# Other due times for the dense expert product, for the copies of its low sums and for the finish of three blocks

## The chip, the core and the metric

The kernel runs on one core of a Trainium2 chip. The metric is the device time of one execution in microseconds (us). TensorE (PE), VectorE (DVE), ScalarE (ACT), GpSimd (POOL) and SyncE (SP) each work through a program of their own in order, and wait for each other by semaphores.

## What is computed

One step of a one-layer decoder trunk in fp32 for 512 prompt rows and 32 sample rows, with D = 2048. Adaptive norms, window attention, a spatial gating unit and an output projection come first. Then each row picks 16 experts for each of 8 heads out of 16384, by a product of two sets of 128 keys, and the expert layer is

```
u    = expert_u[idx]                                  # 128 rows of 2048 for each token
act  = gelu(einsum('thkd,td->thk', u, hb))            # a dot of each with the token
coef = gate * act
out  = einsum('thk,thkd->td', coef, expert_v[idx])    # weighted sum of 128 rows of expert_v
```

The result is gated, added to the rows of before the expert layer, and normed.

## The kernel before

Rows lie in five blocks: four of 128 prompt rows (0 to 3) and one of 32 sample rows (4, called SB). The sample rows are spread over 128 partitions four slots at a time, so they have 32 slots and not 128. The slots of all blocks make one stream, s = 0 to 543: 0 to 127 is block 0, 128 to 255 block 1, 256 to 383 block 2, 384 to 511 block 3, and 512 to 543 the sample rows.

For each s GpSimd gathers 128 rows of expert_u (1 MB) into one of four u slots (L2425), and VectorE multiplies and sums them with the tokens (L2156, "dot", semaphore u_done). After eight of them ScalarE takes the gelu (L1386), and VectorE makes the coefficients (L2058). GpSimd gathers the next u row when a slot is free, that is, when the dot of four places earlier is done.

**The sum over expert_v is done in two ways.** For block 3 and the sample rows ("gathered", slots 384 to 543) GpSimd gathers the v rows too, 24 places behind (LAG), and VectorE adds them up (L2074, L2076, "add"). For blocks 0 to 2 ("dense") the whole of expert_v is read and multiplied on TensorE by a matrix of coefficients. The matrix is built from the slots in *quads* of four tokens, 32 to a block: VectorE makes one-hot rows of the keys (L2047), ScalarE scales them by the coefficient (L1405), TensorE multiplies the two (L1005) and ScalarE copies the result out (L1416) and, after each eighth quad, stores it to memory (dense_coefs). There are two one-hot buffers, and two banks. Ahead of a block's quads TensorE transposes gates and keys (L996), when the block's last coefficient is there, ScalarE copies that (L1395), and only then can VectorE make the first one-hot.

**Tiles.** The dense product has 384 tiles of expert_v, 128 rows by 1024 columns (512 KB) each. Tiles 0 to 127 (N_LOW) are the low half of the columns for blocks 0 and 1, so they need nothing of block 2. Tiles 128 to 383 (high) are pairs: the low half again for block 2 alone, then the high half for all three blocks. In the trace a low tile is 8 matmul records of L1013, and a high pair is 4 and 12. SyncE loads tiles into a ring of six (V_DENSE) as TensorE frees them, and the coefficients of four key rows (a chunk, 512 KB for low tiles and 768 KB for high ones) into a ring of three. The first high chunk waits for the last store of block 2's coefficients.

**The order of the work** on TensorE, ScalarE and VectorE is written as side programs. Each yields a due time, in units of s, before each piece of its work, and `Side.upto(s)` puts in all pieces that are due, smallest due time first:

```
        while self.due and min(d[:2] for d in self.due)[0] <= t:
            t0, i, p = min(self.due, key=lambda d: d[:2])
```

VectorE and ScalarE call it after the work of each s, TensorE once with everything, so that on TensorE the due times set the order alone. The times that matter here, worked out: `t_quad(1, QUADS)` is 287.8; block 2 (`C_FROM[2]` = 390.5) has its transposes on TensorE due at 390.9, and its quads from 391.5 in steps of 0.4; `t_quad(2, QUADS)` is 404.3. Low tile m is due at 290.8 + 1.2 m, tile 127 at 443.2, and all high tiles follow in one piece.

`reload` on ScalarE waits at T_LOW for the last low tile and for u_done of 256, and copies the low sums of blocks 0 and 1 from PSUM into the token buffers (L1429, semaphore low_free), before high tile 129 may write the banks. T_KEPT and T_SAMPLE stay as they are.

`end_high` finishes blocks 0 to 2. On VectorE, at T_HIGH + b, it gates the sums and adds the rows of before the layer (L2085, L2086), at T_HIGH + 3.5 it makes the means and at T_HIGH + 5 it scales (L2101); ScalarE has the squares and roots (L1450, L1455) at T_HIGH + 0.5 and later, and the stores. Its first step on VectorE is

```
                    if b == 0:
                        dv.wait_ge(tile_used, len(TILES))
                        dv.wait_ge(kept_loaded, 32)
                        dv.wait_ge(x1_back, 48)
```

where x1_back is the reload of those rows by SyncE, issued after the last tile is used. The last dot is at s = 543, the last add at s = 567.

Of the kernel before, what the change touches and what calls it, by code (L numbers as in the profile page):

```python
# [126 lines left out]
QUADS = P // 4  # L127
# [7 lines left out]
N_LOW = len(TILES)  # L135
# [92 lines left out]
C_FROM = [131.0, 258.0, 390.5]  # L228
# [3 lines left out]
def t_quad(b, q):  # L232
    return C_FROM[b] + 1.0 + C_STEP[b] * q


def t_tile(m):
    if m < N_LOW:
        return t_quad(1, QUADS) + 3.0 + 1.2 * m
    return t_tile(N_LOW - 1) + 0.1


T_LOW = 421
T_HIGH = 565
T_KEPT = 434
T_SAMPLE = 499

# [33 lines left out]
def trunk_step(nc, x_prompt, x_sample, cache_k, cache_v, c_prompt, c_sample, w_ada, b_ada, g_norm1, w_in,  # L280
# [3 lines left out]
    with ctx:  # L284
# [12 lines left out]
        def at(offset, *shape, rows=P):  # L297

            n = math.prod(shape)
            assert offset + n <= WORDS  # L300
            v = arena[0:rows, offset:offset + n]
            if len(shape) == 2:
                v = v.rearrange("p (a b) -> p a b", b=shape[1])
            if len(shape) == 3:
                v = v.rearrange("p (a b c) -> p a b c", b=shape[1], c=shape[2])
            return v
# [252 lines left out]
        def _(pe):  # L559
# [462 lines left out]
            def dense():  # L1022
                for m in range(N_LOW):
                    yield t_tile(m)
                    if m == 0:
                        pe.wait_ge(scb_copied, 6 * PH)
                        pe.wait_ge(qry_copied, 4 * PH - 2)
                    tile_loaded(m)
                    for b in TILES[m][2]:
                        ins = tile_of_block(m, b)  # L1030
                    ins.then_inc(tile_used, 1)
                yield t_tile(N_LOW)
                pe.wait_ge(quad_taken, QUADS * DENSE)
                for m in range(N_LOW, len(TILES)):
                    tile_loaded(m)
                    for b in TILES[m][2]:
                        if m == N_LOW + 1 and b < 2:
                            pe.wait_ge(low_free, b + 1)
                        ins = tile_of_block(m, b)
                    ins.then_inc(tile_used, 1)  # L1040
# [17 lines left out]
        def _(act):  # L1058
# [364 lines left out]
            def reload():  # L1423
                yield T_LOW
                act.wait_ge(u_done, 2 * SLOTS)
                act.wait_ge(tile_used, N_LOW)
                for b in range(2):
                    sums = ps[:, BANK[0, b]:BANK[0, b] + 2, :].rearrange("p a n -> p (a n)")
                    A.copy(h2[b][:, 0:HALF], sums).then_inc(low_free, 1)  # L1429
                yield T_KEPT  # L1430
                act.wait_ge(idx_ready, heads_of(2, PH))
                act.wait_ge(idx_ready, heads_of(3, PH))
                act.dma_start(gate2_kept, mod_dram[0, 5 * D:6 * D].partition_broadcast(P)).then_inc(kept_loaded, 16)
                act.dma_start(gfin_kept, g_final.partition_broadcast(P)).then_inc(kept_loaded, 16)
                yield T_SAMPLE
                act.wait_ge(gate_done, heads_of(SB, PH))
                for q in range(4):
                    r = slice(NS * q, NS * q + NS)
                    act.dma_start(idx_rep[r, :], idx_all[0:NS, SB, r]).then_inc(slot_rep, 16)
                    act.dma_start(gate_rep[r, :], gate_all[0:NS, SB, r]).then_inc(slot_rep, 16)  # L1440
                row = mod_dram[1, 5 * D:6 * D]
                act.dma_start(gate2_kept_s, bass.AP(row.tensor, row.offset, [[6 * D, DECB], [0, DECT], [1, D]])).then_inc(kept_s_loaded, 16)
# [4 lines left out]
            def square(b, i, junk):  # L1447
                c = (66 + b, (90, 91)[b == SB])[i] if b >= DENSE else 66 + b
                cols = halves(b)[i] if b >= DENSE else slice(0, D)
                A.activation(junk, h2[b][0:ROWS[b], cols], ACT.Square, accum_out=stat[0:ROWS[b], c:c + 1]).then_inc(fin_sq[b // DENSE], 1)  # L1450

            def root(b):
                act.wait_ge(fin_ms[b // DENSE], b % DENSE + 1)
                s1 = stat[0:ROWS[b], 66 + b:67 + b]
                A.activation(s1, s1, ACT.Sqrt).then_inc(fin_rt[b // DENSE], 1)  # L1455
# [28 lines left out]
            def end_high():  # L1484
                for b in range(DENSE):
                    yield T_HIGH + b + 0.5
                    act.wait_ge(fin_x[0], 2 * (b + 1))
                    if b >= 2:
                        act.wait_ge(fin_sq[0], b - 1)
                    square(b, 0, at(CB0 + D * (DENSE + b % 2), D))  # L1490
                yield T_HIGH + 4.0
                for b in range(DENSE):
                    root(b)
                yield T_HIGH + 6.0
                for b in range(DENSE):
# [19 lines left out]
        def _(dv):  # L1515
# [562 lines left out]
            def end_block(b):  # L2078
                for half in range(2):
                    cols = slice(half * HALF, (half + 1) * HALF)  # L2080
                    sums = ps[:, BANK[half, b]:BANK[half, b] + 2, :].rearrange("p a n -> p (a n)")
                    if half == 0 and b < 2:
                        sums = h2[b][:, cols]
                        dv.wait_ge(low_free, b + 1)
                    link(V.tensor_tensor(sums, sums, gate2_kept[:, cols], ALU.mult))  # L2085
                    V.tensor_tensor(h2[b][:, cols], x1_dense[b][:, cols], sums, ALU.add).then_inc(fin_x[0], 1)  # L2086

            def mean(b):
                ms = stat[0:ROWS[b], 66 + b:67 + b]
                dv.wait_ge(fin_sq[b // DENSE], b + 1 if b < DENSE else 2 * (b - DENSE + 1))  # L2090
                if b >= DENSE:
                    other = 91 if b == SB else 90
                    link(V.tensor_tensor(ms, ms, stat[0:ROWS[b], other:other + 1], ALU.add))
                V.tensor_scalar(ms, ms, 1.0 / D, EPS, ALU.mult, ALU.add).then_inc(fin_ms[b // DENSE], 1)
# [32 lines left out]
            def end_high():  # L2127
                for b in range(DENSE):
                    yield T_HIGH + b
                    if b == 0:  # L2130
# [3 lines left out]
                    end_block(b)  # L2134
                yield T_HIGH + 3.5
                for b in range(DENSE):
                    mean(b)
                yield T_HIGH + 5.0
                for b in range(DENSE):
# [343 lines left out]
```

## Time and profile before

| what | value |
|---|---|
| median of 3 runs | 3850.18 us (3850.08 to 3855.12) |
| the profiled execution | 3850.18 us, span 3848.4 us |
| mean granted TensorE clock | 0.898 |
| HBM read | 1328.24 MB |
| dots on VectorE (L2156) | 544, 2290 ns each |
| matmul records of the dense product (L1013) | 3072 |
| chain that ended last | PE 47%, DMA 33%, DVE 13% |

Times are counted from the span's start. The span is what the profiler saw of the execution, whose own time is 1.8 us longer. A record of a matmul has a modelled end, so that the time of many is best read from the starts of the first and the last.

### The profile page before, as it was taken

Reading aid. Unit: us, or ns where it says so; the run is one execution under the profiler, and the core shown is the slowest. Engines: PE = TensorE matmul, PEld = TensorE weight load, DVE = VectorE, ACT = ScalarE, POOL = GpSimd, SP = SyncE. Lnnn points to the kernel's source line nnn. Section 1 sums busy time; section 2 is a strip of 40 time slices with the busy share of each in tenths; the row PEclk is TensorE's granted clock in tenths of the full one; section 3 lists DMA queues with packets and bytes.
Section 4 is the critical chain, followed back from the end, with each engine's and each line's share of the span. In section 5 each row is a group of like instructions: output and inputs, shape, how many; then the busy total and the mean of one; then the engine's idle time right before and its main releaser. Section 6 shows DMA issues by size and latency. Waiting matters only on the chain.

```text
span 3848.4 us, 28805 instructions
## 1 busy us (share of the span) xinstructions
PE 3147.8 (82%) x9975; PEld 1833.9 (48%) x9975; DVE 2353.9 (61%) x3568; ACT 574.3 (15%) x1367; POOL 928.5 (24%) x779
## 2 busy tenths in 40 slices
PE   4999997979995577796877888896888888988894
PEld 1333443833342444344655555564555555555562
DVE  3110215889976844467977677766577776656633
ACT  1000201121112445311341000320000000000001
POOL 3000001233343411243213232122222222222310
PEclk8999998989997689897977899898989899999997
DMA  9999556889997899988979999899999999999982
GB/s 312 397 360 369 211 186 241 342 321 409 386 357 312 289 412 412 382 318 328 353 266 370 417 416 416 332 342 417 417 416 416 416 416 416 416 417 416 412 309 98
DMA packets 333043, 1369.99 MB, mean 356 GB/s; under 512 B 28393, under 2 KB 77545, under 8 KB 224505
## 3 DMA queue, kind: packets, MB, share of 16 engines
q0 software_dynamic: 106912, 749.72, 48.8%
q1 hardware_dynamic: 173434, 578.15, 39.2%
q10 hardware_dynamic: 52552, 40.27, 3.2%
q8 instruction: 81, 1.33, 0.1%
q14 instruction: 64, 0.52, 0.0%
HBM read 1328.24 MB, written 38.96 MB: 355 GB/s over the span
## 4 chain that ended last, share of the span: by engine, by line
PE 47%; DMA 33%; DVE 13%; issue 3%; ACT 2%; SPq 1%; POOL 0%; DVEq 0%; ACTq 0%; POOLq 0%
DMA arena<-in_expert_v_dram 22%; PE ps L1013 20%; PE ps L609 7%; DVE arena L2156 5%; PE ps L818 4%; PE ps L768 3%; DMA arena<-in_cache_k_dram 3%; PE ps L700 3%; PE ps L567 2%; DMA arena<-in_w_in_dram 2%; DMA arena<-in_expert_u_dram,arena 2%; DMA arena<-in_w_ada_dram 2%; PE ps L597 2%; PE ps L1005 1%; DVE arena L2047 1%
## 5 line engine op out<-in xcount | busy, mean ns | idle before, releaser
L1013 PE MATMUL ps<-arena 128*128 128x512 f32 x3072 | 1454.0, 635 | 240.7 <-DMA arena<-in_expert_v_dram 198.7
L2156 DVE CUSTOM_DVE_ANT_0 arena<-arena 128x2048 f32<-128x2048 f32 x544 | 1242.0, 2290 | 345.8 <-DMA arena<-in_expert_u_dram,arena 341.0
L1013 PEld LDWEIGHTS ps<-arena 128*128 128x128 f32 x3072 | 945.6, 311 | 741.8 <-issue 427.5
L2425 POOL DMA_INDIRECT arena<-in_expert_u_dram,arena x544 | 724.4, 1332 | 1750.2 <-DVE arena L2156 1572.6
L2076 DVE SCALAR_TENSOR_TENSOR arena<-arena 128x2048 f32<-128x2048 f32 x158 | 371.8, 2353 | 232.3 <-issue 195.2
L818 PE MATMUL ps<-arena 128*128 128x512 f32 x896 | 408.9, 610 | 0.4 <-DVE arena L2007 0.2
L567 PE MATMUL ps<-arena 128*128 128x128 f32 (+3 forms) x954 | 157.6, 318 | 171.4 <-DMA arena<-in_cache_k_dram 49.7
L609 PE MATMUL ps<-arena 128*128 128x512 f32 x640 | 291.0, 608 | 7.9 <-DMA arena<-in_w_in_dram 7.9
L818 PEld LDWEIGHTS ps<-arena 128*128 128x128 f32 x896 | 169.4, 194 | 245.6 <-issue 238.2
L2425 POOL DMA_INDIRECT arena<-in_expert_v_dram,arena x160 | 161.1, 1007 | 482.1 <-DVE arena L2076 419.8
L567 PEld LDWEIGHTS ps<-arena 128*128 128x128 f32 (+3 forms) x954 | 127.6, 168 | 238.6 <-issue 82.0
L1386 ACT ACTIVATE arena<-arena 128x8 f32<-128x8 f32 x68 | 14.4, 211 | 1380.0 <-DVE arena L2156 1379.9
L768 PE MATMUL ps<-arena 128*128 128x288 f32 (+1 forms) x896 | 216.3, 403 | 2.0 <-DMA arena<-in_w_query_dram 1.1
L1005 PE MATMUL ps<-arena 128*128 128x128 f32 x768 | 129.4, 325 | 102.7 <-ACT arena L1405 102.7
L609 PEld LDWEIGHTS ps<-arena 128*128 128x128 f32 x640 | 120.9, 194 | 174.5 <-issue 174.4
L768 PEld LDWEIGHTS ps<-arena 128*128 128x128 f32 x896 | 173.4, 195 | 40.4 <-issue 2.7
L1005 PEld LDWEIGHTS ps<-arena 128*128 128x128 f32 x768 | 117.0, 230 | 136.6 <-ACT arena L1405 119.9
L1068 ACT ACTIVATE arena<-ps 128x512 f32<-128x512 f32 (+5 forms) x255 | 127.7, 535 | 316.8 <-PE ps L567 300.8
L1405 ACT ACTIVATE arena<-arena 128x128 f32<-128x128 f32 x384 | 122.4, 390 | 174.1 <-DVE arena L2047 173.6
L597 PE MATMUL ps<-arena 128*32 128x512 f32 x768 | 107.8, 673 | 48.5 <-DMA arena<-in_w_ada_dram 44.0
L2047 DVE TENSOR_TENSOR arena<-arena 128x1024 f32<-128x1024 f32 x96 | 116.3, 1221 | 48.6 <-PE ps L1005 40.4
L1647 DVE TENSOR_TENSOR arena<-ps,arena 128x512 f32<-128x512 f32 x6 | 4.1, 690 | 222.1 <-PE ps L597 222.1
(246 smaller groups left out, 1752.6 us busy)
## 6 DMA issues: line engine op xcount, KB each, us to landing
arena<-in_expert_v_dram SPq DMA_DIRECT2D x384, 512.0 KB
arena<-in_w_ada_dram SPq DMA_DIRECT2D x96, 1024.0 KB, 10.8
arena<-in_w_in_dram SPq DMA_DIRECT2D x80, 1024.0 KB, 8.8
arena<-in_w_query_dram SPq DMA_DIRECT2D x36, 1024.0 KB
arena<-in_w_out_dram SPq DMA_DIRECT2D x32, 1024.0 KB, 5.1
dense_coefs<-arena ACTq DMA_DIRECT2D x12, 2048.0 KB, 14.8
arena<-in_cache_k_dram SPq DMA_DIRECT2D x24, 1024.0 KB
arena<-in_cache_v_dram SPq DMA_DIRECT2D x24, 1024.0 KB
```

The costliest lines, as they stand in the source:

```text
L567: ins = TT(ps[0:cols, bank, at_col:at_col + rows], src, ident[0:rows, 0:rows])
L597: ins = MM(ps[QUAD * j:QUAD * j + QUAD, 4, :], c_t[:, k, :], w[:, j, :], start=(k == 0), stop=(k == KD - 1))
L609: ins = MM(ps[:, banks[b], :], h_ta[:, 4 * q + k, b * P:(b + 1) * P], w[:, k, :], start=(q + k == 0), stop=(q + k == 6))
L768: ins = MM(ps[:, 2 + o, 0:n], w[:, k, o * P:(o + 1) * P], lhs[:, 4 * q + k, 0:n], start=(q + k == 0), stop=(q + k == 6))
L818: ins = MM(ps[:, b, :], lhs[:, 4 * q + k, cols_b(b)], w[:, k, :], start=(q + k == 0), stop=(q + k == 6))
L1005: ins = MM(ps[:, n % 2, i * P:(i + 1) * P], one_hot[n % 2][:, 1, i * P:(i + 1) * P], one_hot[n % 2][:, 0, i * P:(i + 1) * P], start=True, ...
L1013: ins = MM(ps[:, BANK[half, b] + c, :], weights, dense_v[m % V_DENSE][:, c * NC:(c + 1) * NC], start=(m == FIRST_TILE[half, b]), stop=(m = ...
L1068: turn_taken(A.activation(dst, src, func), key)
L2047: V.tensor_tensor(one_hot[n % 2].rearrange("p i (t n) -> p i t n", n=P), iota_key.unsqueeze(1).unsqueeze(1).broadcast_to(wide), slot_t[:, ...
L2076: V.scalar_tensor_tensor(out=acc, in0=value, scalar=scale, in1=acc, op0=ALU.mult, op1=ALU.add).then_inc(add_done, 1)
L2156: V.tensor_tensor_reduce(out=u_slot[s % RING], in0=u_slot[s % RING], in1=h2[b], scale=1.0, scalar=0.0, op0=ALU.mult, op1=ALU.add, accum_ou ...
L2425: nc.gpsimd.indirect_dma_start(out=slot, out_offset=None, in_=table, in_offset=bass.IndirectOffsetOnAxis(ap=idx, axis=0),).then_inc(loaded ...
```

## The change

The low tiles get another spacing (0.7945 in place of 1.2), the high ones a due time after the quads of block 2 (407.3 in place of 443.3), T_LOW goes from 421 to 405.8, and T_HIGH from 565 to 520. Nothing else is edited.

```diff
--- before.py
+++ after.py
@@ -235,12 +235,12 @@
 
 def t_tile(m):
     if m < N_LOW:
-        return t_quad(1, QUADS) + 3.0 + 1.2 * m
-    return t_tile(N_LOW - 1) + 0.1
-
-
-T_LOW = 421
-T_HIGH = 565
+        return t_quad(1, QUADS) + 3.0 + (C_FROM[2] - t_quad(1, QUADS) - 1.0) * m / N_LOW
+    return t_quad(2, QUADS) + 3.0
+
+
+T_LOW = t_quad(2, QUADS) + 1.5
+T_HIGH = 520
 T_KEPT = 434
 T_SAMPLE = 499
```

## Rows read from the trace of the kernel before

**Rows 1.** The page, section 2: GB/s moved in 40 slices of 96.2 us.

```profile
GB/s 312 397 360 369 211 186 241 342 321 409 386 357 312 289 412 412 382 318 328 353 266 370 417 416 416 332 342 417 417 416 416 416 416 416 416 417 416 412 309 98
```

**Rows 2.** Busy time by stretch; last: granted clock, DMA share, GB/s.

```profile
core 0: us, PE busy (x) PEld busy (x) DVE busy (x) ACT busy (x) POOL busy (x), PEclk, DMA share, GB/s
2060.00:2438.00 378.00, 328.80 (x671) 206.76 (x672) 277.54 (x455) 19.99 (x37) 110.60 (x99) 0.91 1.02 416
2438.00:2541.00 103.00, 80.36 (x351) 60.28 (x350) 77.25 (x109) 59.80 (x166) 14.34 (x12) 0.92 0.85 297
...
2691.00:3446.00 755.00, 650.31 (x1382) 425.96 (x1383) 514.71 (x621) 22.95 (x42) 194.91 (x192) 0.92 1.02 416
...
3706.00:3789.00 83.00, 82.55 (x193) 58.75 (x191) 2.35 (x1) 0.00 (x0) 0.00 (x0) 1.00 0.45 152
```

**Rows 3.** DMA queues and issues, 2691 to 3446 us: packets, MB, share.

```profile
q0 software_dynamic: 27894, 203.12, 65.2%
q1 hardware_dynamic: 27886, 107.50, 35.2%
...
arena<-dense_coefs SPq DMA_DIRECT2D x21, 768.0 KB
```

**Rows 4.** Chain of waits, 3600 us to the end: start, us, what.

```profile
3692.04 96.53 PE ps L1013 x220
...
3817.55 3.60 PE ps L1053 x4
...
3830.45 2.35 DVE arena L2101
```

**Rows 5.** Line L2156 (dots), before 2438 us and from 3437 us on.

```profile
L2156 DVE CUSTOM_DVE_ANT_0 arena<-arena x393: 2269/2291/2343, 634.6 to 2433.4; 128x2048 f32<-128x2048 f32 x197
...
L2156 DVE CUSTOM_DVE_ANT_0 arena<-arena x24: 2282/2293/2293, 3436.1 to 3616.1; 128x2048 f32<-128x2048 f32 x24
```

**Rows 6.** Line L1013 (dense product): before 2438.5, from 3443, from 3574 us.

```profile
L1013 PE MATMUL ps<-arena x672: 592/592/1214, 2059.8 to 2438.0; 128*128 128x512 f32 x168
...
L1013 PE MATMUL ps<-arena x668: 592/592/1214, 3444.8 to 3788.0; 128*128 128x512 f32 x167
...
L1013 PE MATMUL ps<-arena x424: 592/592/1212, 3573.5 to 3788.0; 128*128 128x512 f32 x142
```

**Rows 7.** Timelines of VectorE and of ScalarE, block 2's start.

```profile
2439.48 2.36 DVE L2047 TENSOR_TENSOR arena<-arena 128x1024 f32<-128x1024 f32 x2 [3.70 <-ACT arena L1395]
...
2438.97 0.48 ACT L1395 COPY arena<-ps 128x384 f32<-128x384 f32 x1 [6.76 <-PE ps L996]
```

**Rows 8.** Chain of waits, 2540 to 2760 us.

```profile
2540.47 44.77 PE ps L1013 x104
...
2668.69 22.70 DMA arena<-dense_coefs
```

**Rows 9.** Groups by line, 2438 to 2541 us: busy, mean ns, idle before.

```profile
L2047 DVE TENSOR_TENSOR arena<-arena 128x1024 f32<-128x1024 f32 x32 | 38.2, 1221 | 27.4 <-PE ps L1005 23.5 <-ACT arena L1395 3.7
```

**Rows 10.** Chain of waits, after the quads of block 1.

```profile
2038.26 14.03 DMA dense_coefs<-arena
...
2052.35 7.18 DMA arena<-dense_coefs
```

**Rows 11.** Timeline of ScalarE around the copies of the low sums.

```profile
2672.09 1.93 ACT L1429 COPY arena<-ps 128x1024 f32<-128x1024 f32 x2 [55.68 <-PE ps L1013]
...
2677.54 0.21 ACT L1386 ACTIVATE arena<-arena 128x8 f32<-128x8 f32 x1 [0.60 <-DVE arena L2156]
```

**Rows 12.** Timeline of VectorE: last steady add, the end.

```profile
3706.56 2.35 DVE L2076 SCALAR_TENSOR_TENSOR arena<-arena 128x2048 f32<-128x2048 f32 x1 [1.40 <-DMA arena<-in_expert_v_dram,arena]
3798.41 1.23 DVE L2085 TENSOR_TENSOR arena<-arena 128x1024 f32<-128x1024 f32 x1 [89.50 <-DMA arena<-x_mid]
...
3803.21 2.35 DVE L2076 SCALAR_TENSOR_TENSOR arena<-arena 128x2048 f32<-128x2048 f32 x1
3805.47 1.22 DVE L2085 TENSOR_TENSOR arena<-arena 128x1024 f32<-128x1024 f32 x1
```

## The prediction

> **What bounds the kernel now.** I read the page first, for the bytes moved in 40 slices [rows 1]: they stand near 416 GB/s from the 23rd slice on, with a dip in slices 26 and 27 and a fall in the last two. That is the expert stage, so I cut it by its events with the view by stretches [rows 2]: 2060 to 2438 us (low tiles, first part), 2438 to 2541 (coefficient quads of block 2 with some low tiles between them), then the other low tiles, from 2691 on the high tiles beside the gather stream, and the end. The reader should see that DMA is full at 416 GB/s in the first and the third row shown, 297 in the second, and that in the last (3706 to 3789) it moves 152 GB/s while TensorE is busy for 82.55 of 83 us. So two workers share one DMA: the gather stream (u and v rows for VectorE, queue q0) and the tile loads (q1). While both run, q0 takes 203.12 MB and q1 107.50 MB of 755 us [rows 3], about two to one. In these 755 us GpSimd issued 192 gathers, one each 3.9 us, and TensorE did 1382 records [rows 2], 16 to a pair of high tiles, a pair each 8.7 us. When the gathers are over, TensorE is the limit: 220 records in 96.53 us, 0.439 us each [rows 4], 7.0 us for the 16 records of a pair. The two workers end at about the same time. That is the state that the change disturbs.
>
> Next I placed VectorE's stream against PE's order. 393 dots (s = 0 to 392) start before 2438 [rows 5], and TensorE had done 672 records of the dense product by then, eight to a low tile: 84 tiles [rows 6]. By the old due times (290.8 + 1.2 m) exactly tiles 0 to 83 are due before block 2's transposes at 390.9. Both meet at 2438: VectorE's timeline shows its first one-hot (L2047) idle for 3.70 us, released by ScalarE's copy (L1395), which itself waited 6.76 us on the transposes (L996) [rows 7]. So VectorE, after s = 392, can do nothing until TensorE reaches the transposes in its order. They meet within 4 us now.
>
> **First part: tiles at 0.7945 instead of 1.2.** Nothing differs before 2438.6 on any engine: the same tiles wait on the same loads. Then TensorE's order puts the transposes behind tile 125 (290.8 + 0.7945 x 125 = 390.1; tile 126 is 390.91), so 42 more low tiles come first. VectorE's wait at L2047 grows by them. Queued behind it are all dots, adds and the choices; GpSimd's gathers stop when four u slots are full, ScalarE's copy waits too. The tiles then have the DMA alone, and TensorE goes at its own pace: 104 records in 44.77 us [rows 8] is 0.4305 each, and 0.439 at the end [rows 4]. 42 x 8 = 336 records by these are 145 to 147 us; with 2 or 3 us for the first ones, whose loads still share with four gathers, 148. The transposes come at 2587.
>
> Then the 32 quads. Today they take 102 us (2438.6 to 2540.5) with 11 tiles between them. With only tiles 126 and 127 left among them, the floor is VectorE, busy 77.25 of the 103 us [rows 2], mostly 32 one-hots and 14 dots; the ceiling is today's 102. Of VectorE's waits 27.4 us stand before L2047, 23.5 of them for quads on TensorE [rows 9], which mostly sat behind a tile; a few must stay, as the handshake one-hot, scale, quad has two buffers only. I take 85, so the quads end at 2672 instead of 2540.5: **the gather stream is 131 us late** from here on. The last store and the first chunk of high coefficients then stand in line, 14.03 and 7.18 us in the same place after block 1 [rows 10], so high tiles start at about 2695, against 2691.5 now, where the chunk's load began at 2668.69 and took 22.70 [rows 8]. The 42 low tiles pulled ahead have won TensorE nothing: it only did them while the gathers stood still.
>
> **T_LOW, 421 to 405.8.** It moves ScalarE's two copies of the low sums. They now wait 55.68 us for tile 127 with the gelus behind them; yet the next gelu (2677.54) waited 0.60 us for its own dot [rows 11], so none was late. In the new place tile 127 is done long before. Worth nothing either way.
>
> **Second part: T_HIGH, 565 to 520.** This puts the finish of blocks 0 to 2 on VectorE after s = 520 and not behind the last dot. It begins with a wait for all 384 tiles and for the reload of the mid rows, which SyncE issues after them. Behind it stand 23 dots (s = 521 to 543) and 47 adds. VectorE passes that place at about 3443 now (the dot of s = 520 is the first of the last 24 and starts at 3436.1 [rows 5]; coefficients and an add follow it), so at 3574 after. Which records has TensorE left then? Today 424 start from 3573.5 on [rows 6]; being 3.5 us late adds 7: 431. With the gathers stopped they take 0.439 each: 189 us. TensorE ends at 3763, **25 us earlier than its 3788.6**, because the end of its work no longer shares the DMA. VectorE goes on 9.8 us later (3788.6 to 3798.4 now [rows 4, 12]): 3773. It was held for 199 us.
>
> What is left for VectorE: 23 dots at 2.30, 47 adds at 2.27 (their pitch back to back, 3803.21 to 3805.47 [rows 12]; dots alike), three times the four operations of a block's end at 4.8 us (3798.41 to 3803.21), three scalings at 2.5 with their small ones [rows 4], block 3's own end at 7 and some 2 for small ones: 53 + 107 + 14.4 + 7.4 + 7 + 2 = 190 us. The DMA side: 70 gathers of 1.049 MB, 8 of them landed in the slots, 62 x 1.049 MB / 416 GB/s = 156 us if the gathers alone fill the DMA, and 62 x 3.75 = 233 us if they keep the pace of the adds today (2.35 and 1.40 of waiting [rows 12]). The row of full DMA is nearer, as nothing else loads; I take 200 for both together (floor 190, ceiling 245). Then the sample rows: from the fold of the sample sums (3817.55 [rows 4]) to 3848.4 is 31 us; the three scalings inside are gone, but the squares on ScalarE now show, so 26. Sum: 3773 + 200 + 26 = 3999 in the span. The profiled execution took 3850.18 for a span of 3848.4, and is itself the median: 1.8 more, **4001**.
>
> The page of the Trainium skill "DMA: Bandwidth & Descriptors", section Specifications, gives about 358 GB/s as the HBM limit of one core. The trace differs: 416 GB/s held for 755 us [rows 2], nearly all of it reads. By the page's figure the 62 gathers would be an estimated 182 us, still under the 190 of VectorE.
>
> **Rivals.** (a) The second hold costs nothing: all tiles are done by s = 520. Then the last steady add ends at 3709 + 131 = 3840, the rest of today's end (3798.4 to 3848.4) follows, and some 10 us are won as the tiles finish first: 3880, or 3882 as a time. Against it: 424 records lie behind 3573.5 in the trace, and it would take all of them to be gone. (b) The first hold costs nothing, as when 126 tiles were done when VectorE gets to s = 392. Then the second one starts at 3443 with 668 records [rows 6]: 293 us, 3736, and 3746 + 200 + 26 + 2 = 3974. Against it: 84 tiles at 2438, and the 3.70 us that VectorE waits already. It shows that the second hold alone is dear. (c) The other side: bytes alone decide. The engines' hold only turns the gathers' share over to the tiles, the same bytes pass at 416 GB/s and the dip of 2438 to 2541 fills: 103 x (1 - 297/416) = 29 us less, 3821. This decides if TensorE takes a low tile with its coefficients (0.655 MB: 512 KB and a quarter of a chunk of 512 KB) in under 1.57 us, and a pair of high ones (1.25 MB, with a quarter of 768 KB [rows 3]) in under 3.0. It takes 3.44 and 7.0, and 3706 to 3789 shows the result, 152 GB/s. The page "DMA: Bandwidth & Descriptors", section Queues, rings and completion order, says that each DMA engine goes round the queues which have work, packet by packet; alone it would speak for (c), since an empty gather queue leaves everything to the tiles. The trace agrees with the rule (27,894 packets of q0, 27,886 of q1 [rows 3]), yet what is left over finds no taker there. (d) That the edit does nothing is out: the order of programs comes from these numbers alone.
>
> **How the numbers follow.** Both holds as described: 0.86; (a) 0.05, (b) 0.05, (c) 0.03; something else, mostly slower, 0.01. Bounds of the main case: quads 77 and VectorE's rest 190 give 8 + 10 us less (each us of quads moves the end by about one), 3983; quads 102 and 245 give 17 + 45 more, 4063. I take 3950 to 4060, which takes in (b) and leaves (a) and (c) out. A measurement of this kernel can tell about 0.2%, 7.7 us, from no change. Only (c) is faster: 0.03; between, 0.01; slower, 0.96.
>
> **What the changed profile would show.** VectorE idle for about 150 us before a one-hot at 2436 to 2590, released by ScalarE's L1395 copy, with GpSimd waiting on L2156; DMA in that stretch near 190 GB/s instead of 297 to 416; high tiles from about 2695, not earlier; no long wait before the L1429 copies; VectorE idle again for about 200 us from 3574, released by the load of the mid rows; the last record of the dense product near 3763; then dots and adds almost back to back for some 200 us, with nothing on TensorE. If VectorE's first idle time is short, the meeting at 2438 was misread; if the second is, the tile count at s = 520 was. If both are there and the time is still near 3850, the sum after 3763 is wrong: the gathers had been further on.

## The result, and the profile after

Slower: 3989.15 us median (3984.95 to 3992.59, 4 runs) against 3850.13 us for the kernel before in the same measurement (3835.31 to 3855.12). The ratio is 1.0367, 95% interval [1.0337, 1.0397]; forecast were 4001 us and a range of 3950 to 4060. The profiled execution took 3985.69 us, its span 3983.9.

Busy time by stretch, after; columns as in [rows 2]:

```profile
2436.00:2587.00 151.00, 147.21 (x341) 104.45 (x342) 1.37 (x3) 0.48 (x1) 0.95 (x1) 0.99 0.60 212
2587.00:2677.00 90.00, 55.64 (x271) 48.27 (x270) 75.31 (x107) 58.69 (x164) 14.49 (x12) 0.72 0.68 222
...
2691.00:3571.00 880.00, 761.87 (x1622) 499.66 (x1623) 596.15 (x719) 26.25 (x48) 230.77 (x229) 0.92 1.02 416
3571.00:3761.00 190.00, 185.92 (x428) 131.30 (x426) 3.90 (x4) 0.00 (x0) 1.89 (x2) 0.98 0.56 198
...
3771.00:3875.00 104.00, 0.00 (x0) 0.00 (x0) 103.25 (x77) 12.96 (x18) 65.46 (x34) 0.50 0.83 333
3875.00:3965.00 90.00, 0.38 (x1) 0.18 (x2) 84.24 (x47) 3.18 (x5) 62.94 (x29) 0.50 0.96 387
3965.00:3984.00 19.00, 6.87 (x8) 0.89 (x6) 7.76 (x9) 2.50 (x5) 0.00 (x0) 0.50 0.06 14
```

The first row is the first hold: VectorE busy for 1.37 of 151 us, DMA at 212 GB/s. The second is the quads, still far below 416 GB/s. The third is the shared stretch, which looks as before. The fourth is the second hold, VectorE busy for 3.90 of 190 us and DMA at 198 GB/s. The next two have an idle TensorE, as the stream goes on alone, and the last is the end of the sample rows.

Timeline of VectorE and then of ScalarE, after, answering to [rows 7] and [rows 12]:

```profile
2587.03 2.36 DVE L2047 TENSOR_TENSOR arena<-arena 128x1024 f32<-128x1024 f32 x2 [149.66 <-ACT arena L1395]
```

```profile
2586.52 0.48 ACT L1395 COPY arena<-ps 128x384 f32<-128x384 f32 x1 [152.75 <-PE ps L996]
```

```profile
3573.97 2.35 DVE L2076 SCALAR_TENSOR_TENSOR arena<-arena 128x2048 f32<-128x2048 f32 x1 [1.43 <-issue]
3771.26 1.23 DVE L2085 TENSOR_TENSOR arena<-arena 128x1024 f32<-128x1024 f32 x1 [194.94 <-DMA arena<-x_mid]
```

The first one-hot of block 2 was idle for 149.66 us where it was 3.70, released by the same copy. The finish of block 0 was idle for 194.94 us, released by the reload of the mid rows.

Chain of waits, after, in both holds (answers to [rows 4] and [rows 8]), and line L1013 from 3571 us on (answers to [rows 6]):

```profile
2443.51 142.64 PE ps L1013 x328
```

```profile
3581.63 179.67 PE ps L1013 x412
3762.16 8.91 DMA arena<-x_mid
```

```profile
L1013 PE MATMUL ps<-arena x428: 592/592/1213, 3570.5 to 3760.7; 128*128 128x512 f32 x143
```

328 and 412 records in a row, at 0.435 and 0.436 us: in both holds TensorE sets the pace. From 3571 on, 428 records were left; before, 424 from 3574 on. So the dense product had hardly moved ahead, while the stream was 134 us late: the dot of s = 520 starts at 3570.16 and not 3436.1 [rows 5].

### The profile page after: what moved, and what is told of

Its sections match the earlier page's. It is cut to its first block, busy times and chain, and to the rows that moved or that the text cites. A ratio compares the mean times of both kernels' runs of the same rounds, so it can differ in the third digit from the quotient of the medians.

```text
span 3983.9 us, 28807 instructions
## 1 busy us (share of the span) xinstructions
PE 3130.4 (79%) x9975; PEld 1846.3 (46%) x9975; DVE 2351.0 (59%) x3568; ACT 576.4 (14%) x1369; POOL 987.7 (25%) x779
## 4 chain that ended last, share of the span: by engine, by line
PE 48%; DMA 30%; DVE 13%; issue 4%; ACT 2%; POOL 1%; SPq 1%; DVEq 0%; ACTq 0%; POOLq 0%
PE ps L1013 22%; DMA arena<-in_expert_v_dram 18%; PE ps L609 7%; DVE arena L2156 5%; PE ps L818 4%; PE ps L768 4%; DMA arena<-in_cache_k_dram 3%; PE ps L700 3%; PE ps L567 2%; DMA arena<-in_expert_u_dram,arena 2%; DMA arena<-in_w_ada_dram 2%; DMA arena<-in_w_in_dram 2%; PE ps L597 2%; PE ps L1005 1%; DVE arena L2076 1%
## 5 line engine op out<-in xcount | busy, mean ns | idle before, releaser
L1013 PE MATMUL ps<-arena 128*128 128x512 f32 x3072 | 1422.0, 624 | 217.4 <-DMA arena<-in_expert_v_dram 180.4
L2156 DVE CUSTOM_DVE_ANT_0 arena<-arena 128x2048 f32<-128x2048 f32 x544 | 1241.7, 2289 | 319.1 <-DMA arena<-in_expert_u_dram,arena 313.9
L1013 PEld LDWEIGHTS ps<-arena 128*128 128x128 f32 x3072 | 945.3, 310 | 692.1 <-issue 366.0
L2425 POOL DMA_INDIRECT arena<-in_expert_u_dram,arena x544 | 743.4, 1366 | 2067.5 <-DVE arena L2156 1877.6
L818 PE MATMUL ps<-arena 128*128 128x512 f32 x896 | 406.6, 607 | 0.4 <-DVE arena L2007 0.2
L609 PE MATMUL ps<-arena 128*128 128x512 f32 x640 | 290.1, 607 | 10.2 <-DMA arena<-in_w_in_dram 10.2
L2425 POOL DMA_INDIRECT arena<-in_expert_v_dram,arena x160 | 201.4, 1259 | 362.4 <-DVE arena L2076 304.7
L1005 PE MATMUL ps<-arena 128*128 128x128 f32 x768 | 141.5, 346 | 112.9 <-ACT arena L1405 112.8
L2047 DVE TENSOR_TENSOR arena<-arena 128x1024 f32<-128x1024 f32 x96 | 116.6, 1220 | 185.7 <-ACT arena L1395 157.1
```

Of the source, the lines that this page charges most:

```text
L609: ins = MM(ps[:, banks[b], :], h_ta[:, 4 * q + k, b * P:(b + 1) * P], w[:, k, :], start=(q + k == 0), stop=(q + k == 6))
L818: ins = MM(ps[:, b, :], lhs[:, 4 * q + k, cols_b(b)], w[:, k, :], start=(q + k == 0), stop=(q + k == 6))
L1005: ins = MM(ps[:, n % 2, i * P:(i + 1) * P], one_hot[n % 2][:, 1, i * P:(i + 1) * P], one_hot[n % 2][:, 0, i * P:(i + 1) * P], start=True, ...
L1013: ins = MM(ps[:, BANK[half, b] + c, :], weights, dense_v[m % V_DENSE][:, c * NC:(c + 1) * NC], start=(m == FIRST_TILE[half, b]), stop=(m = ...
L2156: V.tensor_tensor_reduce(out=u_slot[s % RING], in0=u_slot[s % RING], in1=h2[b], scale=1.0, scalar=0.0, op0=ALU.mult, op1=ALU.add, accum_ou ...
L2425: nc.gpsimd.indirect_dma_start(out=slot, out_offset=None, in_=table, in_offset=bass.IndirectOffsetOnAxis(ap=idx, axis=0),).then_inc(loaded ...
```

## The experiments

Each kernel is compared with the kernel before on the same chip, whose median in the four groups of runs was 3851 to 3857 us.

### One part at a time

**Tiles and T_LOW alone.** The changed kernel with

```diff
-T_HIGH = 520
+T_HIGH = 565
```

> The first part alone: new tile due times and T_LOW, T_HIGH back at 565. My theory (two holds that add up, the first one 150 us long): VectorE's idle of 150 us before block 2's first one-hot stays, no idle at s = 520, the gather stream 134 us late to its end; tiles and stream now end close together near 3800 to 3840; 3880 us, between 3865 and 3900. Rival A (the finish placed at s = 520 costs nothing, the first hold all): 3989 as with both. Rival B (the first hold costs nothing since the DMA's bytes decide): 3850.

Measured 3886.99 us (3881.98 to 3901.32), ratio 1.0078 [1.0056, 1.0101]. The first hold is there, and VectorE does not wait ahead of the finish:

```profile
2603.76 2.36 DVE L2047 TENSOR_TENSOR arena<-arena 128x1024 f32<-128x1024 f32 x2 [148.13 <-ACT arena L1395]
```

In its profiled execution (3901.32 us, the longest of the four) the tiles end at 3813.6 and the last steady add at 3850: before, the tiles ended 80 us behind the last steady add, now they end 36 us ahead of it, and the 83 us in which TensorE worked alone [rows 2] are gone. This is what keeps a hold of 148 us down to a loss of 30.

**T_HIGH alone.** The kernel before with

```diff
-T_HIGH = 565
+T_HIGH = 520
```

> T_HIGH = 520 alone, tiles as before. My theory: VectorE idle from 3443 while 668 records of the dense product are done at 0.439 us, TensorE ends at 3736, VectorE goes on at 3746 and needs the 193 + 19 us which it needed after its second hold in the changed kernel: 3960 us, between 3945 and 3975. Rival A (the first hold is all of the loss): 3850. Rival C (costs of the two holds are independent and add up to the measured 139 us): 3850 + 139 - 30 = 3959 only if the first part alone gives 3880, so this run and the one before are to be read together: by my theory they overlap, and the two losses (30 and 110) come out as their sum only by chance.

Measured 3958.04 us (3946.78 to 3967.58), ratio 1.0268 [1.0235, 1.0301]. Its chain and VectorE's timeline:

```profile
3441.49 289.62 PE ps L1013 x668
3731.96 8.90 DMA arena<-x_mid
```

```profile
3741.06 1.23 DVE L2085 TENSOR_TENSOR arena<-arena 128x1024 f32<-128x1024 f32 x1 [306.81 <-DMA arena<-x_mid]
```

668 records at 0.434 us, the number that [rows 6] gives for 3443, and an idle VectorE for 306.81 us. TensorE ends 57 us earlier than before, and the kernel is 2.7% slower, since 23 dots and 47 adds stand behind the wait. So rival A of both expectations (one part costs nothing) falls. The losses of the parts, 30 and 101 us, sum to nearly the 139 of both. These runs alone do not rule out that the two costs are simply added (rival C). The traces give the first hold a reason of its own each time. Without the second hold it moves the end of the stream; with it, it moves the end of the tiles, from 3732 us (this run) to 3761. Both moves come to some 30 us here, and half of the first hold, below, costs nothing.

**T_LOW left where it was.** The changed kernel with

```diff
-T_LOW = t_quad(2, QUADS) + 1.5
+T_LOW = 421
```

> The changed kernel with T_LOW back at 421. The prediction called T_LOW free either way. Theory now: that holds for the old tile order alone; in the new one high tile 129 is due right after the quads and waits for ScalarE's two copies, which then stand at s = 421. TensorE would be idle from 2695 to about 2755 (15 places of the stream at some 4.9 us each without tiles beside them), the stream gains some 40 us there and the second hold then begins with some 190 records more: near 4030 us, between 4010 and 4045. Rival (T_LOW is free here too): 3989, and no TensorE idle there.

Measured 4015.77 us (4007.03 to 4033.56), ratio 1.0426 [1.0388, 1.0464]; some 27 us above the changed kernel, or 20 when each is set against the kernel before of its own measurement. TensorE, timeline:

```profile
2690.37 3.77 PE L1013 MATMUL ps<-arena 128*128 128x512 f32 x4 [13.65 <-issue]
2737.10 8.40 PE L1013 MATMUL ps<-arena 128*128 128x512 f32 x12 [42.97 <-ACT arena L1429]
```

TensorE stands for 42.97 us for the copies of L1429. I had expected about 60 of idle time and 41 of loss. In the profiled executions the tiles end at 3790 and not 3761. So moving T_LOW is worth 20 to 28 us in the new order of tiles. In the old order no run moves it alone, but the trace of the kernel before speaks against a move for nothing. ScalarE's timeline, before:

```profile
2616.20 0.21 ACT L1386 ACTIVATE arena<-arena 128x8 f32<-128x8 f32 x1 [65.68 <-DVE arena L2156]
```

At 405.8 the copies would stand ahead of this gelu and of the one before it (2547.39), and in this trace tile 127 let them start at 2672.09 only [rows 11].

### The size of the holds

**Half of the first part.** The kernel before with

```diff
-        return t_quad(1, QUADS) + 3.0 + 1.2 * m
+        return t_quad(1, QUADS) + 3.0 + 0.9577 * m
...
-T_LOW = 421
+T_LOW = 410
```

> Half of the first part: spacing 0.9577, so 105 low tiles and not 84 stand ahead of the transposes, T_LOW 410, T_HIGH 565. My theory: VectorE held 21 x 3.45 = 73 us longer, stream 76 us late, high tiles from about 2666 and not 2691 us, as the tiles behind the quads are fewer. The end is the later of two: stream 3709 + 76 = 3785, tiles 2666 + 2048/1.83 = 3785. They end together, then today's last 50 us: 3837, between 3825 and 3850, so slightly faster than before although VectorE is held for 76 us. Rival (each us of hold costs its share, 30 us for 131): about 3870.

Measured 3835.06 us (3827.96 to 3847.24, 10 runs), ratio 0.9961 [0.9946, 0.9976]: faster, with VectorE held for 79 us. Timeline of VectorE, ahead of the quads and ahead of the finish:

```profile
2517.67 2.36 DVE L2047 TENSOR_TENSOR arena<-arena 128x1024 f32<-128x1024 f32 x2 [79.07 <-ACT arena L1395]
```

```profile
3785.58 1.23 DVE L2085 TENSOR_TENSOR arena<-arena 128x1024 f32<-128x1024 f32 x1 [2.99 <-DMA arena<-x_mid]
```

The finish, which waits for the reload of the mid rows behind the last tile, was idle for 2.99 us only: stream and tiles end together. The rival, by which each us of hold has its price, gave 3870. The loss is no product of the hold's length; it is by how much the later of the two workers is moved.

**The second hold behind the last dot.** The kernel before with T_HIGH = 544 in place of 565.

> The kernel before with T_HIGH = 544, just behind the last dot. My theory (the second hold costs what stands behind it in VectorE's order): the hold begins at about 3622 with 344 records left, TensorE ends at 3771 and VectorE goes on at 3781; behind it only 23 adds and the finish, 76 us, and 19 for the sample rows: 3878 us, between 3865 and 3890. With T_HIGH = 520 it was 3958. Rival (any place before the tiles' end costs alike, since VectorE is held until then): 3958.

Measured 3885.54 us (3878.36 to 3894.94), ratio 1.0085 [1.0057, 1.0112]. VectorE was idle for 163.8 us ahead of the finish, and then had 81 us of work where it had 193 with T_HIGH = 520. The rival, by which any place ahead of the tiles' end costs alike, gave 3958. The price of the wait is what stands behind it.

### What splits the DMA

**One load for a pair of high tiles**, on the kernel before: both are the two halves of the same rows of expert_v, so that 8 KB of a row are moved at once in place of 4 KB.

```diff
+                if m >= N_LOW:
+                    if m % 2 == 0:
+                        sp.wait_ge(tile_used, m + 1 - V_DENSE + 1)
+                        sp.dma_start(at(VD0 + HALF * (m % V_DENSE), D), v_rows[i * NKEY:(i + 1) * NKEY, :]).then_inc(dv_loaded[m % V_DENSE], 16)
+                    return
...
-                pe.wait_ge(dv_loaded[m % V_DENSE], 16 * (m // V_DENSE + 1))
+                if m < N_LOW or m % 2 == 0:
+                    pe.wait_ge(dv_loaded[m % V_DENSE], 16 * (m // V_DENSE + 1))
```

> The kernel before, with each pair of high tiles loaded as one DMA of 128 rows by 8 KB and not as two of 128 rows by 4 KB. Tests what splits the DMA between gathers and tiles. Theory (each DMA engine takes packets of both queues in turn, so bytes split by packet size): tile loads get up to half, high pairs run at TensorE's 7.0 us and not at 8.7, one place of the stream takes 8.8 us in place of 7.75; dense product ends near 3600, then the stream goes on alone at some 2.6 to 2.9 us a gather to about 3765, total 3815 us, between 3795 and 3835. Rival (packets are cut to the same size whatever the row, or the split is set by how much each ring has in flight): two to one stays, 3850 us.

Measured 3796.07 us (3789.56 to 3811.73), ratio 0.985 [0.9815, 0.9886]: faster. Queues of the same stretch as [rows 3], and its busy time:

```profile
q0 software_dynamic: 24616, 179.28, 57.3%
q1 hardware_dynamic: 19547, 134.80, 43.0%
```

```profile
2691.00:3446.00 755.00, 740.97 (x1715) 529.09 (x1716) 461.89 (x588) 23.80 (x42) 175.84 (x171) 0.99 1.01 420
```

The ring still holds 3 MB of tiles, in three loads and not six, so the bytes in flight are no more than before. q1 went from 107.50 to 134.80 MB, q0 from 203.12 to 179.28, and TensorE did 1715 records and not 1382; it is busy for 741 of 755 us. Then the tiles end at 3589 and the stream goes on alone at 414 GB/s. The rival (two to one stays) falls. The page of the Trainium skill "DMA: Bandwidth & Descriptors", section Queues, rings and completion order, has the engines go round the queues packet by packet, and the trace agrees: the numbers of packets in [rows 3] are equal, and the queue with the larger ones (7.3 beside 3.9 KB) got the larger part of the bytes. With pair loads the packets have 7.3 and 6.9 KB, and q1 has fewer of them than q0 (19,547 and 24,616): TensorE, which frees the slots, is then near its own limit.

**Pair loads with T_HIGH = 528.**

> Pair loads (8 KB rows, 3796 us) and T_HIGH = 528. There the tiles end at 3591 and VectorE gets to s = 528 at about 3608, so the finish finds everything ready: no hold. Theory: the finish of blocks 0 to 2 moves from behind the last add into a stretch where VectorE is busy for 89% and waits for gathers otherwise; the last 50 us become 19, and 8 to 15 us of the finish show in the stretch: 3778 us, between 3765 and 3790. Rival (an early finish is bad in itself, as it delays the adds): 3796 or above.

Measured 3789.34 us (3773.28 to 3798.41) in the first group, which could not be told from 3796. So both were measured again, side by side on one chip.

> The pair loads once more, with more rounds, to stand beside the next two on the same chip: 3796 us, between 3785 and 3810, as in its first measurement.

> Pair loads and T_HIGH = 528 once more. Theory: an early finish with no hold gains the 8 to 18 us which its first profile showed (3779.5 against 3799.2 us of span), so the ratio to pair loads alone is 0.995 to 0.998. Rival (it gains nothing that can be told): same median within 0.1%.

Measured 3790.98 us (3788.04 to 3794.3), ratio 0.9847 [0.9827, 0.9867], for pair loads alone and 3779.15 us (3771.03 to 3780.8), ratio 0.981 [0.9792, 0.9828], with T_HIGH = 528. The second is **the fastest kernel of this study, 71 us below the kernel before**. VectorE did not wait ahead of its finish. The same kind of edit as in the change, with the tiles done before VectorE comes to it, gains some 12 us; the two ranges of this measurement do not overlap.

**The changed kernel with pair loads.**

> The changed kernel with pair loads. Theory: the first hold stays (150 us) and the stream is 134 us late, but the tiles end at 3591 and VectorE is at s = 520 only at about 3640, so the second hold is gone, nothing is idle there. At 3591 the stream has some 15 places more before it than in the kernel with pair loads alone, at 5.2 us each: 3796 + 78 - 15 = 3859 us, between 3840 and 3880. Rival (the second hold is of fixed size): 3990 - 60 = 3930 or more.

Measured 3865.08 us (3853.25 to 3876.0, 10 runs), ratio 1.0039 [1.002, 1.0057]. The first hold is as long as ever, the second is not there (the edit for pair loads adds a line, so that L2047, L1395 and L2085 are L2048, L1396 and L2086 here):

```profile
2586.64 2.36 DVE L2048 TENSOR_TENSOR arena<-arena 128x1024 f32<-128x1024 f32 x2 [149.64 <-ACT arena L1396]
```

```profile
3647.14 1.22 DVE L2086 TENSOR_TENSOR arena<-arena 128x1024 f32<-128x1024 f32 x1
```

The second line has no idle time. So the place s = 520 is not wrong in itself; it is wrong by the tiles that are left when VectorE gets there.

**No low tile between the quads**, with pair loads and T_HIGH = 528:

```diff
-        return t_quad(1, QUADS) + 3.0 + 1.2 * m
+        return t_quad(1, QUADS) + 3.0 + 1.2 * m + (14.5 if m >= 84 else 0.0)
...
-T_LOW = 421
+T_LOW = 432
```

> Pair loads, T_HIGH = 528, and low tiles 84 to 127 due 14.5 later, so that none stands between block 2's quads; T_LOW 432. The opposite of the first part of the change. Theory: with pair loads the stream ends last and TensorE has 150 us to spare, so what counts is that VectorE is through with the quads sooner: 88 instead of 102 us; high tiles start some 40 us later, which costs nothing. 3788 - 12 = 3775 us, between 3762 and 3790. Rival (the later start of the high tiles puts TensorE last again): 3800 or more.

Measured 3805.47 us (3800.17 to 3816.11), ratio 0.9891 [0.9874, 0.9909]: 26 us slower than without the edit, outside what I had expected, and by size what the rival gave (3800 or more). The quads were over sooner, but the tiles ended at 3606 and not 3575, and VectorE met them:

```profile
3617.99 1.23 DVE L2086 TENSOR_TENSOR arena<-arena 128x1024 f32<-128x1024 f32 x1 [27.70 <-DMA arena<-x_mid]
```

I had left out that T_HIGH = 528 depends on the tiles' end. With T_HIGH = 535 in it:

> The last kernel with T_HIGH = 535 in place of 528, so that VectorE comes to the finish after the tiles' end. Theory: the 27.7 us for which VectorE was held there are gone; what stays is the gain of the shorter quads: 3805 - 28 = 3777, or a few us less, between 3762 and 3785, at least level with 3779. Rival (what made that kernel slow is the late start of the high tiles, not the hold): 3800.

Measured 3791.44 us (3781.22 to 3798.64), ratio 0.9845 [0.982, 0.987], above the range that I gave. The hold is gone and 14 us came back, not 28. Against 3779 the shorter quads have gained nothing. The stream is ahead at first: the dot of s = 408 starts at 2530.1 where it was 2546.5 with pair loads and T_HIGH = 528, that of s = 520 at 3519.3 where it was 3540.4. But the tiles are behind: they end at 3602 and not 3575. From 2437 to 3640 us both kernels move the same bytes, at 405 and 404 GB/s, and from 2600 to 3610 the DMA is full in both, at 419. At 3640 VectorE has 122 and 121 us of work left. So with pair loads it is the DMA that bounds this part, and the lead of the stream was taken from the tiles. My expectation for the shorter quads had left that out. (The median of this kernel lies 10 us above the execution that was profiled, whose span was 3779.5.)

## Why the prediction was right

**The meeting at 2438** held: the profiles are alike until there. **The first hold**: said were transposes at 2587; ScalarE's copy behind them starts at 2586.52. **The quads** took from 2587 to 2677.4, 90 us for a predicted 85 with bounds of 77 and 102. **The store and the first chunk** behind them took 13.5 us where I had 23, and the two misses nearly cancel: high tiles start at 2690.9 for 2695. **The stream's delay** was 134 us at s = 520 for 131. With 42 tiles pulled ahead, the high tiles won 0.6 us on before. **The second hold**: from 3576.3 for 3574, TensorE's end at 3761.3 for 3763, VectorE on at 3771.3 for 3773. The experiments with one part each show that both holds are real and that rivals (a) and (b), at 3882 and 3974, came near what the parts do alone, 3887 and 3958, (b) with VectorE's rest and the end sized too long, as in the sum.

**What was off in size.** VectorE's rest (3771.3 to 3964.6) took 193 us where I took 200. My floor was nearly all of it: VectorE is busy for 187.5 of 194 us. Of the two paces that I weighed for the gathers, 416 GB/s and that of today's adds, the first could have been taken with more weight: alone, the gathers reach it.

```profile
GB/s 0 0 238 194 277 155 326 365 361 427 424 392 427 427 421 419 419 421 422 419 419 419 421 421 419 429 419 338 422 419 422 419 304 417 399 402 405 407 397 96
...
q0 software_dynamic: 8928, 65.02, 83.4%
```

The first row is in 40 slices of 4.9 us. Over the two stretches of the table it is 333 and 387 GB/s, with the stores of blocks 0 to 2 beside them. The end of the sample rows took 19.3 us and not 26. I had carried over the last 10.6 us of the trace before (3837.8 to 3848.4), in which the DMA still moves the stores of blocks 0 to 2, at 322 GB/s; in the changed kernel these were long done, the stretch takes 5.7 us (3978.2 to 3983.9), and the DMA moves 46 GB/s. These two terms are 14 of the 15 us between 3999 and the span. The range's upper end, 4060, was also 3 us below the ceiling of its own sum, 4063, which the result did not come near.

**What was wrong beside the sum.** The step on T_LOW said "Worth nothing either way". Left at 421 in the new order it costs 20 to 28 us, as TensorE's high tile 129 is due much earlier and needs the copies. I had asked only who waits behind ScalarE in the old order, and not who waits for the copies in the new one. In the old order the move would have put the copies ahead of two gelus. The forecast did not suffer, by luck and not by reasoning: the change moves T_LOW and the order of the tiles together.

**Rival (c)**, bytes alone, was rightly small: in the holds the DMA moved 212 and 198 GB/s, since TensorE took a low tile in 3.5 us and a pair of high ones in 7.0, and no faster (0.435 and 0.436 us for a record). By the rule of the Trainium skill named in the prediction ("DMA: Bandwidth & Descriptors", Queues, rings and completion order) the share of the gathers was free for the tiles. The trace agrees, and shows how much of it they took: a pair went from 8.7 to 7.0 us, and the rest of the 416 GB/s was used by nothing.

## What to carry to other kernels

Where due times only set an order, find for both engines the moment at which they pass the piece that is moved, by counting records up to it; the hold is then what stands between, at the pace of the engine that works alone. The price of a wait is what stands behind it on its engine and can only start then, not how long it lasts: a hold of 148 us cost 30 with slack on one side, one of 79 us gained 15, and one wait of 307 us cost 101. When two workers share one full DMA, what one of them wins is taken from the other as long as both run, as in the last experiment. When they end apart, shift the share (here by the size of the rows that are moved at once) before the order.

## What was not expected of the hardware

Gathers with next to nothing beside them run at the highest rate that the shared stretches show: in the changed kernel, up to 420 GB/s and more in parts of 3771 to 3965 us, and 414 over 100 us with pair loads (38.5 of 41.4 MB of it by the gathers' queue), above the 358 GB/s for HBM that the page "DMA: Bandwidth & Descriptors" of the Trainium skill states under Specifications, where it is half of what a pair of cores shares. The number of bytes in a row that is moved at once changes how two queues share the DMA: from 65 to 35% at 8 KB beside 4 KB, to 57 to 43% at 8 KB beside 8 KB, where the tiles' queue was not always full, as TensorE had become its limit.
